# A streaming-encoder trunk on eight cores: down tiles split ahead of the last part, table loads moved, the end of the first gated part reordered

## The chip, the cores and the metric

The kernel runs on all 8 NeuronCores of one Trainium2 chip. Each core computes its own 128 of the 1024 positions, from a window of its own; the cores exchange nothing. The metric is the device time of the slowest core in microseconds.

## The reference

Four residual steps over x (1 x 1024 x 1024, float32), each on an RMS-normed h:

```python
x = x + conv_attn_mixer(h, ...)   # Conformer convolution and chunked attention
x = x + conv_ffn(h, ...)          # the first gated part, "ffn(0)"
x = x + gmlp_mixer(h, ...)        # "the gMLP"
x = x + conv_ffn(h, ...)          # "the last part", ffn(1)

def conv_ffn(h, w_gate, w_up, dw_w, dw_b, w_down):     # D_FF = 2816
    g = causal_dwconv(h @ w_gate, dw_w, dw_b)          # 3 taps
    return (jax.nn.silu(g) * (h @ w_up)) @ w_down

def gmlp_mixer(h, w_in, ...):
    u, v = jnp.split(jax.nn.gelu(h @ w_in), 2, axis=-1)
    v = layer_norm(v, ...)                             # then the masked 128 x 128 mixing
    return (u * sv) @ w_out
```

The RMS norm divides by the root of the mean square of x, so the root of a position can be multiplied in behind the product with the weights.

## The kernel before

**Weights and their splits.** Weights come from memory as a stream of NT tiles of 128 x 1024, two to a DMA, into `raw` (3 slots of two tiles). Up to tile T_GU = 110 each product is made of three passes: a weight is split into a high part `wh` (rounded, by ScalarE, `split(t)`, line 1082) and a low part `wl` (weight less high part, by VectorE, `low(t)`, line 1402, or by GpSimd, line 516, for every tile of ffn(0) and the gMLP's first half whose number leaves 2 when divided by 3), and the data likewise into `hx[:, k, 0]` and `hx[:, k, 1]`. The three passes are high by high, high by low, low by high (line 605). Splits run AHEAD = 5 tiles ahead of the product that needs them; `wh` and `wl` hold NW = 6 tiles. From T_GU on, weights are multiplied as they come, in float32 ("native", line 634 and 1064), out of a ring of 8 pairs, apart from the down tiles of ffn(1), which are split into `down_hi` and `down_lo` (lines 1320 and 1663; 3 buffers each). Their raw data come in pairs, two pairs at a time, by `load_down` in SP's queue; the load of pair j waits until `d_lo` (low parts made) has reached 2(j − 2) + 2. The code keeps no planner: each engine's queue is the order in which its instructions are written, and semaphores tie the queues together.

**A gated part.** `ffn(f)` runs over FB = 22 blocks of 128 hidden features. For each block TensorE makes the gate product and the up product of that block, then the down product of the block before (line 934 for f = 1); down(21) follows at the end. After block 0's gate product it makes the sum of squares (`norm_stats`); ScalarE makes the root from it (`norm_root`: Ln and Exp, from the ROOTS table set), then loads the SILU set (line 1307). VectorE multiplies the root by a mask (`norm_live`, line 1632). A block's chain is: tG = gate product times root (VectorE, line 1673), tap 2 as an Identity activation (ScalarE, 1330), two more taps (VectorE, 1677 and 1679), Silu (ScalarE, 1334), tU = up product times root (1681), hid = tU times tC (VectorE, 1654), its high part (ScalarE, `hidden_high`, 1314), its low part (VectorE, `hidden_low`, 1658), then TensorE's down product. In ffn(0) the splits of coming tiles stand between these steps. In ffn(1) the splits of down tile b + 1 stand at the end of block b, and those of down tile 0 ahead of block 0.

**From ffn(0) to the gMLP.** The last two down products of ffn(0) are down(20) and down(21). As each 256 columns of the result are complete, VectorE adds them to x (line 1700), ScalarE makes hx's high part and the square (lines 1281 and 1285, `norm_high`, after a load of the ROOTS set, line 1344), VectorE the low part (1624, `norm_low`), GpSimd sums the squares (570). The gMLP's v half (tiles T_GV = 94 on) is made in four column groups of four tiles; in group 0 TensorE waits for n_lo of both k of a tile before it starts the tile.

**From the gMLP to the last part.** The gMLP's output (T_GO) is made in 8 tiles m; for each VectorE adds the result to x (line 1743), ScalarE makes hf and the square (1388 and 1392), GpSimd sums. The two products of block 0 of ffn(1) take up hf as it comes; the products for the residual (line 953) and block 1 stand between them and down(0).

Of the kernel before, what the change touches and what calls it, by code (L numbers as in the profile page):

```python
# [20 lines left out]
ALU = mybir.AluOpType  # L21
# [8 lines left out]
KB = D // P  # L30
# [55 lines left out]
DRING = 2  # L86

DHALF = 3


def on_pool(t):
# [22 lines left out]
def ffn_tiles(t0, b):  # L114

    g = t0 + (3 * b - 1 if b else 0)
    return g, g + 1, t0 + (3 * b + 4 if b < FB - 1 else 3 * FB - 1)
# [35 lines left out]
def program(nc, xw, wstream, params, bias, bsp, wsp, hbias, live, out):  # L153
    with ExitStack() as ctx:
# [135 lines left out]
        def down_raw(b):  # L290

            return down_pairs(b // 2)[:, b % 2 * 1024:(b % 2 + 1) * 1024]
# [3 lines left out]
        def bank(i, c0=0, c1=HALF):  # L296
            return PS[i // 2][:, i % 2 * HALF + c0:i % 2 * HALF + c1]
# [52 lines left out]
        def col(c):  # L350
            return par[:, c:c + 1]
# [249 lines left out]
        def _(pe):  # L601
# [397 lines left out]
            for c in range(4):  # L999
                for q in range(4):  # L1000
                    t = T_GV + 4 * c + q
                    pe.wait_ge(*low_ready(t))
                    if c == 0:
                        pe.wait_ge(n_lo, KB + 2 * q + 2)
                    if q == 0 and c >= 2:

                        pe.wait_ge(vg_out, 2 * c - 2)
                    for i in range(2):
                        for kk in range(2):
                            k, tok = 2 * q + kk, slice(2 + i * P, 2 + (i + 1) * P)  # L1010
                            cols = slice(kk * HALF, (kk + 1) * HALF)
                            mm = passes(bank(2 * (c % 2) + i), (hx[:, k, 0, tok], hx[:, k, 1, tok]),
                                        (wh[:, t % NW, cols], wl[:, t % NW, cols]), q == 0 and kk == 0, q == 3 and kk == 1)
                    mm.then_inc(w_used, 1)
                    if c == 0 and q == 3:
                        norm_stats(2)
                    if c == 1 and q == 0:

                        pe.wait_ge(st_exp, 4)
                        for i in range(2):  # L1020
                            mm = pe.matmul(bank(4, 264 + 2 * i, 265 + 2 * i), rstdN[:, 2 + i * P:2 + (i + 1) * P], ident[:, 0:1],
                                           start=True, stop=True)
                        mm.then_inc(rv_done, 1)
# [47 lines left out]
        def _(act):  # L1071
# [220 lines left out]
            for m in range(KB):  # L1292
                split(T_OUT + m + AHEAD)
                norm_high(1, m, 0)
                if m == 5:
# [2 lines left out]
                    act.activation(wsum[:, :, 2:], rows, ACT.Copy).then_inc(wsum_in, 1)  # L1298
                    act.activation(wsum[:, :, 0:2], rows[:, :, P - 2:P], ACT.Copy).then_inc(wsum_in, 1)

            def ffn(f):
                t0 = (T_FFN0, T_FFN1)[f]
                g0, up_n = ffn_cols(f)
                gate_n = MIX - g0
                b0 = FB * f
                norm_root(2 * f + 1)
                act.preload_act_table_set(SILU)

                def hidden_high(b):
                    act.wait_ge(hid, b0 + b + 1)  # L1310
                    if b >= 2:

                        act.wait_ge(w_used, ffn_tiles(t0, b - 2)[2] + 1)
                    act.activation(hidh[:, b % 2, 0:up_n], tU[:, b % 2, 0:up_n], ACT.Copy).then_inc(hid_hi, 1)

                def down_high(b):

                    act.wait_ge(dn_in[b // 2 % DRING], 16 * (b // 2 // DRING) + 16)
                    act.wait_ge(w_used, ffn_tiles(T_FFN1, b - DHALF)[2] + 1 if b >= DHALF else T_GU)
                    act.activation(down_hi[b % DHALF], down_raw(b), ACT.Copy).then_inc(d_hi, 1)  # L1320

                if f:
                    down_high(0)
                for b in range(FB):
                    tg_, tu_, td_ = ffn_tiles(t0, b)
                    dw = C_DW + 4 * (b0 + b)
                    if f == 0:
                        split(tg_ + AHEAD)
                    act.wait_ge(g_out, b0 + b + 1)
                    act.activation(tC[:, b % 2, 0:up_n], tG[:, b % 2, 2:2 + up_n], ACT.Identity, scale=col(dw + 2), bias=col(dw + 3)).then_inc(g_tap2, 1)  # L1330
                    if f == 0:
                        split(tu_ + AHEAD)
                    act.wait_ge(g_tap0, b0 + b + 1)
                    act.activation(tC[:, b % 2, 0:up_n], tC[:, b % 2, 0:up_n], ACT.Silu).then_inc(g_silu, 1)
                    if f == 0 and b:
                        split(tu_ + 1 + AHEAD)
                    hidden_high(b)
                    if f and b < FB - 1:
                        down_high(b + 1)
                if f == 0:  # L1340
                    split(t0 + 3 * FB - 1 + AHEAD)

            ffn(0)
            act.preload_act_table_set(ROOTS)
            for m in range(KB):
                norm_high(2, m, X_OUT)

# [38 lines left out]
            for m in range(KB):  # L1386
                act.wait_ge(x_add, X_FFN0 + m + 1)
                act.activation(hf[:, m, :], x[:, m, OWN:MIX], ACT.Copy, scale=col(NORM_G[3] + m)).then_inc(n_hi, 1)
                if m >= 3:
                    act.wait_ge(n_sum, (KB - 1) * 2 + m - 2)  # L1390
                dst = sq[:, m % 2, OWN:MIX] if m else ssum[:, OWN:MIX]
                act.activation(dst, x[:, m, OWN:MIX], ACT.Square).then_inc(n_sq, 1)
            ffn(1)
            act.wait_ge(m_done, KB // 2)
            act.activation(result[:, 0:HALF], bank(4), ACT.Copy).then_inc(out_ready[0], 1)
# [2 lines left out]
        def _(dve):  # L1398
# [237 lines left out]
            for m in range(KB):  # L1636
# [3 lines left out]
                low(T_OUT + m + AHEAD)  # L1640
                norm_low(1, m)

            def ffn(f):
                t0 = (T_FFN0, T_FFN1)[f]
                g0, up_n = ffn_cols(f)
                gate_n = MIX - g0
                b0 = FB * f
                norm_live(2 * f + 1)

                def hidden(b):  # L1650
                    U = tU[:, b % 2, 0:up_n]
                    dve.wait_ge(up_out, b0 + b + 1)
                    dve.wait_ge(g_silu, b0 + b + 1)
                    dve.tensor_tensor(U, U, tC[:, b % 2, 0:up_n], ALU.mult).then_inc(hid, 1)

                def hidden_low(b):
                    dve.wait_ge(hid_hi, b0 + b + 1)
                    dve.tensor_tensor(hidl[:, b % 2, 0:up_n], tU[:, b % 2, 0:up_n], hidh[:, b % 2, 0:up_n].bitcast(F32), ALU.subtract).then_inc(hid_lo, 1)  # L1658

                def down_low(b):  # L1660

                    dve.wait_ge(d_hi, b + 1)
                    dve.tensor_tensor(down_lo[b % DHALF], down_raw(b), down_hi[b % DHALF].bitcast(F32), ALU.subtract).then_inc(d_lo, 1)

                if f:
                    down_low(0)

                for b in range(FB):
                    tg_, tu_, td_ = ffn_tiles(t0, b)
                    dw = C_DW + 4 * (b0 + b)  # L1670
                    G, C, U = tG[:, b % 2, 0:gate_n], tC[:, b % 2, 0:up_n], tU[:, b % 2, 0:up_n]
                    dve.wait_ge(w_used, tg_ + 1)
                    dve.tensor_tensor(G, bank(b % 2, 0, gate_n), rstdN[:, g0:MIX], ALU.mult).then_inc(g_out, 1)  # L1673
                    if f == 0:
                        low(tg_ + AHEAD)
                    dve.wait_ge(g_tap2, b0 + b + 1)
                    dve.scalar_tensor_tensor(out=C, in0=tG[:, b % 2, 1:1 + up_n], scalar=col(dw + 1), in1=C, op0=ALU.mult, op1=ALU.add).then_inc(g_tap1, 1)  # L1677
                    dve.wait_ge(g_tap1, b0 + b + 1)
                    dve.scalar_tensor_tensor(out=C, in0=tG[:, b % 2, 0:up_n], scalar=col(dw), in1=C, op0=ALU.mult, op1=ALU.add).then_inc(g_tap0, 1)
                    dve.wait_ge(w_used, tu_ + 1)  # L1680
                    dve.tensor_tensor(U, bank(2 + b % 2, 0, up_n), rstdN[:, g0 + 2:MIX], ALU.mult).then_inc(up_out, 1)
                    if f == 0:
                        low(tu_ + AHEAD)
                    hidden(b)
                    if f == 0 and b:
                        low(tu_ + 1 + AHEAD)
                    hidden_low(b)
                    if f and b < FB - 1:
                        down_low(b + 1)
                if f == 0:  # L1690
                    low(t0 + 3 * FB - 1 + AHEAD)
# [49 lines left out]
            for m in range(KB):  # L1741
                dve.wait_ge(w_used, T_GO + 2 * m + 2)
                dve.tensor_tensor(x[:, m, OWN:MIX], x[:, m, OWN:MIX], bank(m % 2, 0, OWN + 2), ALU.add).then_inc(x_add, 1)
            ffn(1)
            dve.wait_ge(w_used, NT)
            dve.tensor_copy(result[:, HALF:D], bank(5)).then_inc(out_ready[1], 1)
# [96 lines left out]
```

## Time and profile before

| what | value |
|---|---|
| runs, us | 684.16, 653.59, 654.43 (median 654.43) |
| the profiled execution, us | 653.86 |
| its span (slowest core, core 6), us | 652.1 |
| spans of the cores, us | 648.6 to 652.1 |
| mean granted TensorE clock of the cores | 0.994 to 0.997 |
| TensorE matmuls busy | 632.3 us, 97% of the span |
| VectorE busy | 392.6 us, 60% |
| ScalarE busy | 311.5 us, 48% |
| GpSimd busy | 110.8 us, 17% |
| DMA, mean | 186 GB/s |

The profiled execution's time is the whole launch, the span what lies between the first and the last instruction of the core. PE is TensorE, DVE VectorE, ACT ScalarE, POOL GpSimd, SP the engine that issues the DMAs. An engine's busy share is an average over stages; granted clock is the share of full speed that TensorE had. In a timeline, the bracket tells how long the engine stood idle before the row and which instruction released it. The sections of the kernel lie like this: the convolution and attention up to some 230 us, ffn(0) from 230.67 to 421.9 us, the gMLP up to 533 us, ffn(1) up to 649 us.

### The profile page before, as it was taken

The page shows a single profiled execution, that of the slowest core. Times are in us where ns is not written, and L with a number is a line of the kernel's source. Part 1 is how long each engine was busy: PE and PEld are TensorE (multiplying, and loading weights), DVE is VectorE, ACT ScalarE, POOL GpSimd, SP SyncE. Part 2 cuts the span into 40 slices and gives each one's busy share as a digit, 9 for nine tenths or more (in the row PEclk, how much of TensorE's full clock was granted, in tenths as well). Part 3 has the DMA queues.
Part 4 walks back from the last instruction along what each step waited for, and adds up shares of the span by engine and source line. Part 5 has one row for each costly group of instructions (what it writes and reads, how often), then busy time and mean ns, then how long its engine had stood idle before and what let it go on. Part 6 is the DMA issues. An engine that isn't in the chain of part 4 may idle for free.

```text
span 652.1 us, 11644 instructions; the slowest of 8 cores (648.6 to 652.1 us)
## 1 busy us (share of the span) xinstructions
PE 632.3 (97%) x4693; PEld 597.2 (92%) x4693; DVE 392.6 (60%) x780; ACT 311.5 (48%) x535; POOL 110.8 (17%) x122
## 2 busy tenths in 40 slices
PE   3999999999999999999999999899999998999998
PEld 2889999988889999999999999888899998999996
DVE  3687899975774868555555555656134105665664
ACT  4645554326553765554555554676321124444343
POOL 0000000100000437444444422343000010000000
PEclk9999999998999999999999999999999998999999
DMA  8673313203342556555555599535387795999920
GB/s 246 197 241 129 130 65 106 86 1 79 87 161 67 194 194 202 194 187 194 190 170 169 182 293 345 202 130 193 130 262 261 257 309 185 312 328 337 329 69 32
DMA packets 21668, 121.43 MB, mean 186 GB/s; under 512 B 2272, under 2 KB 5600, under 8 KB 8432
## 3 DMA queue, kind: packets, MB, share of 16 engines
q1 hardware_dynamic: 21616, 120.70, 55.9%
q8 instruction: 37, 0.61, 0.4%
q14 instruction: 15, 0.12, 0.1%
HBM read 120.17 MB, written 0.52 MB: 185 GB/s over the span
## 4 chain that ended last, share of the span: by engine, by line
PE 83%; DVE 11%; ACT 3%; DMA 1%; issue 1%; SPq 0%; ACTq 0%; DVEq 0%
PE ps L605 48%; PE ps L634 16%; DVE acc L1479 5%; PE ps L934 5%; PE ps L1064 4%; PE ps L863 3%; PE ps L659 2%; DVE wl L1402 2%; PE ps L841 2%; DMA xnew<-xw 1%; PE ps L1035 1%; ACT rk L1179 1%; DVE kraw L1495 1%; DVE kl L1503 1%; ACT wh L1082 0%
## 5 line engine op out<-in xcount | busy, mean ns | idle before, releaser
L605 PE MATMUL ps<-hx,wh 128*128 128x258 f32 (+1 forms) x704 | 127.3, 282 | 0.0
L1082 ACT ACTIVATE wh<-raw 128x1024 fp32r<-128x1024 f32 x110 | 114.7, 1052 | 25.0 <-PE ps L605 19.7
L1402 DVE TENSOR_TENSOR wl<-raw,wh 128x1024 fp32r<-128x1024 f32 x83 | 105.2, 1274 | 21.5 <-ACT wh L1082 21.5
L605 PEld LDWEIGHTS ps<-hx,wh 128*128 128x128 f32 x704 | 108.7, 189 | 0.1
L605 PE MATMUL ps<-hx,wl 128*128 128x258 f32 (+1 forms) x352 | 99.0, 281 | 0.0
L516 POOL TENSOR_TENSOR wl<-raw,wh 128x1024 fp32r<-128x1024 f32 x27 | 65.1, 2411 | 122.1 <-ACT wh L1082 122.1
L634 PEld LDWEIGHTS ps<-hf,ring 128*128 128x128 f32 x704 | 82.9, 193 | 1.5
L634 PE MATMUL ps<-hf,ring 128*128 128x130 f32 (+1 forms) x704 | 83.4, 277 | 0.0
L605 PEld LDWEIGHTS ps<-hx,wl 128*128 128x128 f32 x352 | 66.7, 189 | 0.0
L1330 ACT ACTIVATE tC<-tG,par 128x256 f32<-128x256 f32 (+1 forms) x44 | 24.1, 547 | 76.0 <-DVE tG L1673 76.0
L605 PE MATMUL ps<-hhB,wh 128*128 128x288 f32 (+2 forms) x128 | 45.0, 352 | 10.6 <-DVE hlB L1419 10.4
L605 PE MATMUL ps<-hidh,wh 128*128 128x256 f32 x176 | 49.9, 283 | 0.6 <-DVE hidl L1658 0.6
L605 PE MATMUL ps<-hidh,wl 128*128 128x256 f32 x176 | 49.8, 283 | 0.0
L1479 DVE SCALAR_TENSOR_TENSOR acc<-a,par,acc 128x258 f32<-128x258 f32 x120 | 49.7, 480 | 0.0
L605 PE MATMUL ps<-hidl,wh 128*128 128x256 f32 x176 | 49.4, 280 | 0.0
L1673 DVE TENSOR_TENSOR tG<-ps,rstdN 128x258 f32<-128x258 f32 (+1 forms) x44 | 15.8, 358 | 44.2 <-PE ps L605 44.0
L605 PE MATMUL ps<-wh,hx 128*128 128x512 f32 x128 | 41.0, 397 | 1.4 <-DVE hx L1624 1.4
L605 PE MATMUL ps<-hlB,wh 128*128 128x288 f32 (+2 forms) x128 | 39.1, 306 | 0.0
L605 PE MATMUL ps<-hhB,wl 128*128 128x288 f32 (+2 forms) x128 | 39.1, 306 | 0.0
L1677 DVE SCALAR_TENSOR_TENSOR tC<-tG,par,tC 128x256 f32<-128x256 f32 (+1 forms) x44 | 21.6, 491 | 26.5 <-ACT tC L1330 26.5
L605 PEld LDWEIGHTS ps<-hhB,wh 128*128 128x128 f32 x128 | 24.6, 192 | 13.4 <-issue 11.5
L605 PEld LDWEIGHTS ps<-hidh,wh 128*128 128x128 f32 x176 | 33.1, 188 | 0.8 <-DVE hidl L1658 0.8
(226 smaller groups left out, 1335.8 us busy)
## 6 DMA issues: line engine op xcount, KB each, us to landing
raw<-wstream SPq DMA_DIRECT2D x70, 1024.0 KB, 5.4
ring<-wstream SPq DMA_DIRECT2D x28, 1024.0 KB, 10.1
bm<-bias SPq DMA_DIRECT2D x16, 320.0 KB, 3.0
ringd<-wstream SPq DMA_DIRECT2D x5, 1024.0 KB, 8.0
xold<-xw SPq DMA_DIRECT2D x2, 896.0 KB, 13.0
xnew<-xw SPq DMA_DIRECT2D x4, 384.0 KB, 8.1
x<-xw SPq DMA_DIRECT2D x8, 129.0 KB, 2.9
raw<-wstream SPq DMA_DIRECT2D x2, 512.0 KB, 8.3
```

Source lines behind the costliest of these rows:

```text
L516: pool.tensor_tensor(wl[:, t % NW, :], raw[:, t // 2 % ND, t % 2 * 1024:(t % 2 + 1) * 1024], wh[:, t % NW, :].bitcast(F32), ALU.subtract). ...
L605: mm = pe.matmul(out, a_, b_, start=first and i == 0, stop=last and i == 2)
L634: mm = pe.matmul(out, native(n)[:, half * 1024 + k * P:half * 1024 + (k + 1) * P], hf[:, k, c0:], start=k == 0, stop=k == KB - 1)
L863: mm = pe.matmul(o[:, c0:c0 + P + h], vf[:, 1 + own + b, f], pt[own][:, b, c0:c0 + P + h], start=b == 0, stop=b == blocks - 1)
L934: mm = pe.matmul(bank(4 + i), h[:, b % 2, tok], w[b % DHALF][:, c], start=False, stop=b == FB - 1 and n_ == 2)
L1064: mm = pe.matmul(bank(m % 2, 0, OWN + 2), native(8 + m)[:, b * P:(b + 1) * P], u[:, b, :], start=b == 0, stop=b == GB - 1)
L1082: act.activation(wh[:, t % NW, :], raw[:, t // 2 % ND, t % 2 * 1024:(t % 2 + 1) * 1024], ACT.Copy).then_inc(w_hi, 1)
L1330: act.activation(tC[:, b % 2, 0:up_n], tG[:, b % 2, 2:2 + up_n], ACT.Identity, scale=col(dw + 2), bias=col(dw + 3)).then_inc(g_tap2, 1)
L1402: dve.tensor_tensor(wl[:, t % NW, :], raw[:, t // 2 % ND, t % 2 * 1024:(t % 2 + 1) * 1024], wh[:, t % NW, :].bitcast(F32), ALU.subtract).t ...
L1479: dve.scalar_tensor_tensor(out=acc[:, m, :], in0=a[:, m, k:k + MIX], scalar=col(C_CONVW + m * TAPS + k), in1=acc[:, m, :], op0=ALU.mult, o ...
L1673: dve.tensor_tensor(G, bank(b % 2, 0, gate_n), rstdN[:, g0:MIX], ALU.mult).then_inc(g_out, 1)
L1677: dve.scalar_tensor_tensor(out=C, in0=tG[:, b % 2, 1:1 + up_n], scalar=col(dw + 1), in1=C, op0=ALU.mult, op1=ALU.add).then_inc(g_tap1, 1)
```

## The change

Seven edits. TensorE: in group 0 of the gMLP's v half it waits for each k of a tile, not for both at once. ScalarE: `down_high` becomes a function of its own, and tiles 0 and 1 are called behind m = 3 and m = 4 of the gMLP output; the SILU set is loaded behind block 0's Identity activation, in both gated parts; in the last block of ffn(0), split(97) stands behind `hidden_high`, with the load of the ROOTS set ahead of it. VectorE: `down_low` likewise; in the last block of ffn(0), low(96) and low(97) stand behind `hidden_low`. What is computed stays the same, and no DMA is added.

```diff
+DOWN_EARLY = (3, 4)
...
@@ TensorE, the gMLP's v half
                     pe.wait_ge(*low_ready(t))
-                    if c == 0:
-                        pe.wait_ge(n_lo, KB + 2 * q + 2)
...
                     for i in range(2):
                         for kk in range(2):
                             k, tok = 2 * q + kk, slice(2 + i * P, 2 + (i + 1) * P)
+                            if c == 0 and i == 0:
+                                pe.wait_ge(n_lo, KB + k + 1)
...
@@ ScalarE
                 norm_root(2 * f + 1)
-                act.preload_act_table_set(SILU)
...
-                if f:
-                    down_high(0)
...
                     act.activation(tC[:, b % 2, 0:up_n], tG[:, b % 2, 2:2 + up_n], ACT.Identity, scale=col(dw + 2), bias=col(dw + 3)).then_inc(g_tap2, 1)
+                    if b == 0:
+                        act.preload_act_table_set(SILU)
...
-                    if f == 0 and b:
+                    if f == 0 and 0 < b < FB - 1:
                         split(tu_ + 1 + AHEAD)
                     hidden_high(b)
-                    if f and b < FB - 1:
+                    if f == 0 and b == FB - 1:
+                        act.preload_act_table_set(ROOTS)
+                        split(tu_ + 1 + AHEAD)
+                    if f and 0 < b < FB - 1:
                         down_high(b + 1)
...
             ffn(0)
-            act.preload_act_table_set(ROOTS)
...
                 act.activation(dst, x[:, m, OWN:MIX], ACT.Square).then_inc(n_sq, 1)
+                if m in DOWN_EARLY:
+                    down_high(DOWN_EARLY.index(m))
...
@@ VectorE
-                if f:
-                    down_low(0)
...
-                    if f == 0:
+                    if f == 0 and b < FB - 1:
                         low(tu_ + AHEAD)
                     hidden(b)
-                    if f == 0 and b:
+                    if f == 0 and 0 < b < FB - 1:
                         low(tu_ + 1 + AHEAD)
                     hidden_low(b)
-                    if f and b < FB - 1:
+                    if f == 0 and b == FB - 1:
+                        low(tu_ + AHEAD)
+                        low(tu_ + 1 + AHEAD)
+                    if f and 0 < b < FB - 1:
                         down_low(b + 1)
...
                 dve.tensor_tensor(x[:, m, OWN:MIX], x[:, m, OWN:MIX], bank(m % 2, 0, OWN + 2), ALU.add).then_inc(x_add, 1)
+                if m in DOWN_EARLY:
+                    down_low(DOWN_EARLY.index(m))
```

## Rows read from the trace of the kernel before

Core 6, the slowest. Columns of a timeline: start us, us, engine, line, operation, out<-in, shapes, xcount, [idle before <-releaser].

**Rows 1.** What TensorE (PE) waited for: total us, times, longest
```profile
PE ps L934 <- DVE hidl L1658: 1.8, 1, 1.8
PE ps L605 <- DVE hx L1624: 1.4, 1, 1.4
PE ps L841 <- DVE prob L1588: 1.2, 1, 1.2
...
PE ps L605 <- DVE hidl L1658: 0.6, 1, 0.6
```

**Rows 2.** Windows: busy us by engine, then PEclk, DMA share, GB/s
```profile
160.00:162.00 2.00, 2.00 (x11) 2.00 (x10) 1.34 (x5) 2.00 (x5) 0.00 (x0) 0.50 0.70 170
542.00:544.40 2.40, 0.63 (x6) 0.43 (x4) 1.49 (x5) 1.16 (x4) 0.00 (x0) 1.00 0.01 3
...
546.00:548.00 2.00, 2.00 (x10) 1.90 (x9) 1.39 (x5) 0.67 (x2) 0.00 (x0) 0.50 0.00 0
```

**Rows 3.** TensorE's timeline, start of the last part (start, us)
```profile
538.89 3.74 PE L634 MATMUL ps<-hf,ring 128*128 128x130 f32 x32
544.46 0.50 PE L934 MATMUL ps<-wl,hidh 128*128 128x512 f32 x1 [1.83 <-DVE hidl L1658]
...
551.08 0.48 PE L934 MATMUL ps<-wl,hidh 128*128 128x512 f32 x1
...
552.56 3.74 PE L634 MATMUL ps<-hf,ring 128*128 128x130 f32 x32
556.05 0.48 PE L934 MATMUL ps<-wl,hidh 128*128 128x512 f32 x1
```

**Rows 4.** The chain that ended last, start of the last part
```profile
537.81 1.28 ACT L1307
539.11 1.06 ACT wl L1320
540.26 1.23 DVE wl L1663
```

**Rows 5.** VectorE's timeline, start of the last part
```profile
537.83 0.30 DVE L1632 TENSOR_TENSOR rstdN<-rstdN,liveB 128x130 f32<-128x130 f32 x1 [4.03 <-ACT rstdN L1096]
...
541.41 0.28 DVE L1673 TENSOR_TENSOR tG<-ps,rstdN 128x130 f32<-128x130 f32 x1
...
544.11 0.29 DVE L1658 TENSOR_TENSOR hidl<-tU,hidh 128x128 fp32r<-128x128 f32 x1 [0.38 <-ACT hidh L1314]
```

**Rows 6.** ScalarE's timeline, start of the last part
```profile
541.73 0.49 ACT L1330 ACTIVATE tC<-tG,par 128x128 f32<-128x128 f32 x1 [1.56 <-DVE tG L1673]
543.03 0.31 ACT L1334 ACTIVATE tC<-tC 128x128 f32<-128x128 f32 x1 [0.81 <-DVE tC L1679]
```

**Rows 7.** VectorE in the gMLP output, m = 3 (every m alike)
```profile
519.18 0.29 DVE L1743 TENSOR_TENSOR x<-x,ps 128x130 f32<-128x130 f32 x1 [3.29 <-PE ps L1064]
```

**Rows 8.** TensorE at the turn: first gMLP matmul, then the sum
```profile
423.28 0.47 PE L605 MATMUL ps<-wh,hx 128*128 128x512 f32 x1 [1.41 <-DVE hx L1624]
...
434.51 0.59 PE L914 MATMUL ps<-ssum,ones 128*128 128x256 f32 x2
```

**Rows 9.** ScalarE's timeline at the turn to the gMLP
```profile
417.23 0.42 ACT L1314 ACTIVATE hidh<-tU 128x256 fp32r<-128x256 f32 x1 [0.81 <-DVE tU L1654]
...
419.31 1.28 ACT L1344 ACT_TABLE_LOAD   x1
420.61 0.51 ACT L1281 ACTIVATE hx<-x,par 128x256 fp32r<-128x256 f32 x1
```

**Rows 10.** VectorE's timeline at the turn to the gMLP
```profile
416.78 0.42 DVE L1654 TENSOR_TENSOR tU<-tU,tC 128x256 f32<-128x256 f32 x1
...
421.15 0.90 DVE L1624 SCALAR_TENSOR_TENSOR hx<-x,par,hx 128x256 fp32r<-128x256 f32 x1 [0.66 <-ACT hx L1281]
...
422.30 0.83 DVE L1624 SCALAR_TENSOR_TENSOR hx<-x,par,hx 128x256 fp32r<-128x256 f32 x1
```

**Rows 11.** VectorE in the first output projection: one low part
```profile
225.45 3.02 DVE L1402 TENSOR_TENSOR wl<-raw,wh 128x1024 fp32r<-128x1024 f32 x1
```

More of the change, by code:

```diff
@@ L1299, in _, with down_high @@
                     act.activation(wsum[:, :, 0:2], rows[:, :, P - 2:P], ACT.Copy).then_inc(wsum_in, 1)
+            def down_high(b):
+                act.wait_ge(dn_in[b // 2 % DRING], 16 * (b // 2 // DRING) + 16)
+                act.wait_ge(w_used, ffn_tiles(T_FFN1, b - DHALF)[2] + 1 if b >= DHALF else T_GU)
+                act.activation(down_hi[b % DHALF], down_raw(b), ACT.Copy).then_inc(d_hi, 1)
             def ffn(f):
@@ L1314, in hidden_high @@
                     act.activation(hidh[:, b % 2, 0:up_n], tU[:, b % 2, 0:up_n], ACT.Copy).then_inc(hid_hi, 1)
[L1316 to L1320, printed above, removed]
-                if f:
-                    down_high(0)
                 for b in range(FB):
@@ L1641, in _, with down_low @@
                 norm_low(1, m)
+            def down_low(b):
+                dve.wait_ge(d_hi, b + 1)
+                dve.tensor_tensor(down_lo[b % DHALF], down_raw(b), down_hi[b % DHALF].bitcast(F32), ALU.subtract).then_inc(d_lo, 1)
             def ffn(f):
@@ L1658, in hidden_low @@
                     dve.tensor_tensor(hidl[:, b % 2, 0:up_n], tU[:, b % 2, 0:up_n], hidh[:, b % 2, 0:up_n].bitcast(F32), ALU.subtract).then_inc(hid_lo, 1)
-                def down_low(b):
-                    dve.wait_ge(d_hi, b + 1)
-                    dve.tensor_tensor(down_lo[b % DHALF], down_raw(b), down_hi[b % DHALF].bitcast(F32), ALU.subtract).then_inc(d_lo, 1)
-                if f:
-                    down_low(0)
                 for b in range(FB):
```

## The prediction

> **What bounds the kernel now.** I read the shares of the page first: TensorE's matmuls fill 97% of the span, and no other engine comes near. So only two things can move the time: the places where TensorE stands still, and the stretches where its clock is low. The next view is what TensorE waited for [rows 1]. The reader is to see how short it is. Apart from the wait for data at the very start, which this change does not touch, three of the waits belong to stretches that it edits: 1.8 us before the first down product of the last part (line 934), 1.4 us before the first gMLP product (line 605, for hx), and 0.6 us before the last down product of the first gated part (line 605, for hidl). The wait of 1.2 us in the attention stands outside the change and is used below for comparison only.
>
> The third view is the granted clock in windows around the 1.8 us wait [rows 2]. During the wait and before it the clock is 1.00 (2.4 GHz), and soon after it, at 546 to 548 us, it is 0.50 (1.2 GHz). TensorE is busy there, but at half speed, and no wait shows it. The timeline of TensorE gives its price [rows 3]. At full clock one block takes 556.05 − 551.08 = 4.97 us (six down matmuls and 32 gate and up matmuls). The block that begins after the wait, at 544.46, lasts until 551.08, 6.62 us. So the low clock costs 6.62 − 4.97 = 1.65 us. And its first matmul could have begun earlier: 32 gate and up matmuls take 556.05 − 552.56 = 3.49 us from start to start, so those begun at 538.89 leave the array free at 542.38, and the wait costs 544.46 − 542.38 = 2.08 us. The place as a whole is worth 3.73 us.
>
> The chain that ended last says what stands ahead of the wait [rows 4]: ScalarE's table load (1.28 us), the high part of the first down tile (1.06 us), then VectorE's low part of it (1.23 us). None of the three is needed by the gate branch of block 0, yet all stand ahead of it in the two queues.
>
> **The change, part by part.** First, the start of the last part (ffn(1)). Ahead of block 0, down_high(0) on ScalarE and down_low(0) on VectorE are gone, and the table load now stands behind the Identity activation. VectorE multiplies rstdN at 537.83 for 0.30 us and then, instead of waiting for the down tile, makes tG at once. Taking the 0.03 us that such neighbours need, that is 538.16 instead of 541.41 [rows 5]. tG takes 0.28 us, the Identity follows 0.04 us later and takes 0.49 us [rows 6]: its end is 538.97. Then the table load: 538.99 to 540.27. VectorE's two taps run beside it; between the Identity's end and the Silu before stand 543.03 − 542.22 = 0.81 us, less than the load with its hand-overs (1.32 us), so the load now ends last and the Silu begins at 540.29. From the Silu's start to the end of hidl are 544.40 − 543.03 = 1.37 us, which gives 541.66, and TensorE can start 0.06 us later, at 541.72. It is busy until 542.38. The wait is gone with 0.66 us to spare, and what ends last there is TensorE's own gate and up work of block 1. With the wait I take the low clock away too, since the clock is 1.00 right up to the wait [rows 2]. Gain: 2.08 + 1.65 = 3.73 us. The bounds are 2.08 us if the clock falls all the same, and none if the wait stays.
>
> A rule speaks against this step. In this trace ScalarE's table load costs its 1.28 us and nothing around it: the down tile's activation starts 0.02 us after its end [rows 4]. The Trainium skill (ScalarE: Activation LUTs, section What ACT_TABLE_LOAD costs) counts a drain of some 1.38 us on top of each switch. By that rule the Silu would begin at 541.67, hidl would end at 543.04, and TensorE would still wait 0.72 us.
>
> Where the removed work goes. down_high(0), down_high(1) and the two down_low stand behind m = 3 and m = 4 of the gMLP output now; from block 1 on the order is as before. Each output tile there takes 3.58 us of TensorE, of which VectorE uses 0.29 and then stands idle 3.29 us [rows 7]. The added 1.23 us can start some 2.0 us after the addition (the two short activations and the 1.06 us high part go ahead), so it ends after about 3.2 us, before the next addition. If it were late, TensorE would still not see it, because tile m + 2 alone needs bank m % 2 again. Behind the two on ScalarE wait only hf and the square of the next m, due a whole tile later; GpSimd's sums wait for those. The down pair was queued by SP ahead of the gMLP output, so the added wait for its DMA should find it landed. Cost: 0, at most one late tile of the seven that have slack. No DMA is added. SP gains: its load of the third down pair waited for d_lo to reach 2, which happened inside ffn(1), with two native pairs queued behind it; now it passes early. Ring slots still free by TensorE's progress, so a few transfers move forward into a stretch where the DMA engines moved next to nothing [rows 2].
>
> Second, the turn from ffn(0) to the gMLP. In block 21 the product hid now stands ahead of low(96) on VectorE, and hidden_high ahead of split(97) on ScalarE. VectorE's hid at 416.78 moves forward by the low tile that stood before it (1.23 us as in [rows 4], less 0.10 us of overlap), to 415.65 [rows 10], hidh from 417.23 to 416.10 [rows 9]. So hidl ends near 417.0, before down(20) is done, and the 0.6 us wait [rows 1] is gone. But this isn't the gain: what decides is when hx is ready. After hidh ends (416.52) ScalarE loads the table (to 417.82) and splits tile 97 (to 418.90), VectorE's low(97) follows (418.94 to 420.17), and only then, from 420.08, come the residual additions, which stand behind it in VectorE's queue. One addition (0.41 us) later hx(0) can start, at 420.53; before it was 420.61, because the table load ended then [rows 9]. So the whole of norm_low moves by 0.08 us: from 421.15 to 421.07 for m = 0, ending at 421.97, and from 422.30 to 422.22 for m = 1, ending at 423.05 [rows 10]. One stall simply becomes another cause.
>
> What pays is the finer wait on TensorE. Forty-eight matmuls took 434.51 − 423.28 = 11.23 us [rows 8], 0.234 us each, so three take 0.70 and a tile of twelve 2.81 us. Before, the tile began at 423.28 and the next at 426.09. Now the first three begin at 421.97 + 0.15 = 422.12, the second three at 423.05 + 0.15 = 423.20, and the other six follow: 423.20 + 3 × 0.70 = 425.31. Gain: 0.78 us. Bounds: 0 (below that if VectorE is late, see the rivals), and 0.81 + 0.6, if everything moved by the old wait. hx(2) and hx(3) are made well before 425.3, at some 0.9 us each. The later low(97) frees a slot of raw 1.8 us later for SP; tiles 102 and 103, which come there, are needed after 434.51, over ten microseconds on.
>
> Third, the first block of ffn(0): the table load goes behind its Identity as well, so split and Identity come earlier by 1.28 us and the second split later. TensorE waited for nothing there [rows 1] and the chain to hidl becomes shorter. Cost: 0, and at worst some tenths.
>
> **The sum.** 3.73 + 0.78 = 4.51 us. The profiled execution took 653.86 us (its span of 652.1 us and 1.8 us around it), which gives 649.35. It lies 0.57 us under the median of the runs shown, 654.43; from there it would be 649.92. I take 649.6.
>
> **The rivals.**
> A: the clock falls at the turn. TensorE's stall there becomes two: some 1.0 us, three matmuls, then 0.4 us. For it: in the attention a stall of 1.2 us [rows 1] was followed by a clock of 0.50 [rows 2]. Against: the present 1.4 us stall at the turn [rows 1] has no such price; its 48 matmuls ran at full speed [rows 8]. Price 1.65 us, as measured at the other place: 651.3.
> B: the Silu chain of ffn(1) is late all the same, since the table load now stands inside it. It decides from 0.66 us of lateness. With a second load's length (1.28 us) TensorE waits 0.62 us: 650.2, and 651.9 if the clock falls with it. Against: the 0.02 us in [rows 4]. The skill's rule above gives 650.3.
> C: slower. The place is VectorE's queue at the turn, where low(96) and low(97) now stand ahead of the residual additions. An instruction like them took 3.02 us instead of 1.23 [rows 4, 11], 1.79 us more, while GpSimd made a low part of its own. If that struck low(96), low(97) and the first norm_low, hx would be 5.4 us late, and less the 0.8 us of slack that low(96) has, 4.6 us. The turn would lose 4.6 − 0.78, and after such a stall the clock falls (1.65 us): 5.5 us lost against 3.73 gained, 655.4. It decides from 2.9 us of lateness. Against: GpSimd's own tile 98 is split after tile 97, so it starts when low(97) is almost done. The Trainium skill (GPSIMD Engine Reference, section Specifications) names the interface that GpSimd shares with VectorE; by that rule such lateness needs GpSimd at work.
> D: the change doesn't take away the low clock: it falls in ffn(1) for a reason other than the wait. Then 651.3.
>
> **How the numbers follow.** Forecast, 649.6: 0.74. A: 0.10. B: 0.07. C: 0.03. D: 0.06. The range 648.2 to 652.4 holds the forecast with half a microsecond to a microsecond on either side for what runs differ by, and A, B and D; it leaves out C and part of what executions scatter. A measurement of this kernel can tell about 2% from no change, 13 us. No case reaches that, all of these being within 1% of the time before: faster 0.01, same 0.97, slower 0.02.
>
> **What would show it.** Right: TensorE's wait of 1.8 us at line 934 is gone, the clock in the first blocks of ffn(1) is 1.00, the time from the residual products to the third block's down product is shorter by 3.7 us, the Silu of block 0 begins right at the end of the table load, VectorE shows two low parts inside the gMLP output without a wait of TensorE, and at the turn a stall of about 1.1 us and one of 0.4 us stand in place of 0.6 and 1.4. Wrong: a clock of 0.50 behind the turn (A), a wait for hidl at line 934 (B), low(96) or low(97) above 1.3 us (C), or a clock of 0.50 in ffn(1) without a wait before it (D).

## The result, and the profile after

| | median, us | lowest to highest | runs |
|---|---|---|---|
| before | 654.48 | 653.59 to 684.16 | 4 |
| changed | 650.23 | 649.92 to 650.64 | 4 |

The ratio is 0.994, 95% interval 0.992 to 0.9959: 4.25 us less, a gain clear of the scatter and far under 2%. I had forecast 649.6. The time before of 684.16 comes from a disturbed run; the ratio leaves it out.

The slowest core of the changed kernel's profile is core 1 (span 648.5 us). What its TensorE waited for, to be set against [rows 1] (total us, times, longest; the first row is the wait at the very start, which the change does not touch):

```profile
PE ps L607 <- DVE hlB L1424: 10.9, 1, 10.9
PE ps L607 <- DVE hx L1629: 1.9, 1, 1.9
PE ps L843 <- DVE prob L1593: 1.2, 1, 1.2
```

The 1.8 us wait before the first down product is gone, and so is the 0.6 us wait for hidl. But the wait for hx at the turn has grown from 1.4 to 1.9 us, and it is one wait, not the two that I had forecast. TensorE at the start of the last part, against [rows 3]:

```profile
538.98 3.74 PE L636 MATMUL ps<-hf,ring 128*128 128x130 f32 x32
542.48 0.48 PE L936 MATMUL ps<-wl,hidh 128*128 128x512 f32 x1
...
547.46 0.48 PE L936 MATMUL ps<-wl,hidh 128*128 128x512 f32 x1
...
552.43 0.48 PE L936 MATMUL ps<-wl,hidh 128*128 128x512 f32 x1
```

From the gate and up matmuls of block 1 to down(2) are 552.43 − 538.98 = 13.45 us; before, 556.05 − 538.89 = 17.16 us. That is 3.71 us, and no bracket stands in front of a row. ScalarE and VectorE there, against [rows 5, 6]:

```profile
538.58 0.49 ACT L1329 ACTIVATE tC<-tG,par 128x128 f32<-128x128 f32 x1 [0.69 <-DVE tG L1676]
539.09 1.28 ACT L1331 ACT_TABLE_LOAD   x1
540.38 0.31 ACT L1335 ACTIVATE tC<-tC 128x128 f32<-128x128 f32 x1
```

```profile
541.46 0.29 DVE L1668 TENSOR_TENSOR hidl<-tU,hidh 128x128 fp32r<-128x128 f32 x1 [0.37 <-ACT hidh L1321]
```

The Silu begins 0.01 us after the load ends, hidl is done at 541.75, and TensorE is busy until 542.48. The early down tile stands in the gMLP output, against [rows 7]:

```profile
519.28 0.29 DVE L1749 TENSOR_TENSOR x<-x,ps 128x130 f32<-128x130 f32 x1 [3.29 <-PE ps L1066]
521.19 1.22 DVE L1651 TENSOR_TENSOR wl<-raw,wl 128x1024 fp32r<-128x1024 f32 x1 [1.62 <-ACT wl L1307]
522.86 0.29 DVE L1749 TENSOR_TENSOR x<-x,ps 128x130 f32<-128x130 f32 x1 [0.45 <-PE ps L1066]
```

VectorE is still idle for 0.45 us before the next addition, and that addition waits for TensorE, as before. The split costs nothing there. The transfers moved forward as forecast: from 542 to 548 us the DMA engines were busy for at most 0.01 of the time before, and for 0.96 or more in the changed kernel.

At the turn VectorE, GpSimd and TensorE show where the forecast failed (against [rows 8, 10]):

```profile
412.85 0.43 DVE L1676 TENSOR_TENSOR tG<-ps,rstdN 128x258 f32<-128x258 f32 x1 [2.39 <-PE ps L607]
...
419.46 1.23 DVE L1407 TENSOR_TENSOR wl<-raw,wh 128x1024 fp32r<-128x1024 f32 x1 [0.81 <-ACT wh L1084]
420.60 0.75 DVE L1706 TENSOR_TENSOR x<-x,ps 128x256 f32<-128x256 f32 x2
421.60 1.60 DVE L1629 SCALAR_TENSOR_TENSOR hx<-x,par,hx 128x256 fp32r<-128x256 f32 x1 [0.25 <-ACT hx L1283]
```

```profile
420.45 2.46 POOL L518 TENSOR_TENSOR wl<-raw,wh 128x1024 fp32r<-128x1024 f32 x1 [6.88 <-ACT wh L1084]
```

```profile
423.34 0.47 PE L607 MATMUL ps<-wh,hx 128*128 128x512 f32 x1 [1.91 <-DVE hx L1629]
...
434.61 0.59 PE L916 MATMUL ps<-ssum,ones 128*128 128x256 f32 x2
```

The first norm_low took 1.60 us, where it had taken 0.90. GpSimd's low part of tile 98 runs from 420.45 to 422.91 and lies over nearly all of it. Before, that low part began at 419.38 and only its last 0.6 us met the instruction. The kernel before, core 6:

```profile
412.45 0.43 DVE L1673 TENSOR_TENSOR tG<-ps,rstdN 128x258 f32<-128x258 f32 x1 [2.34 <-PE ps L605]
```

```profile
419.38 2.39 POOL L516 TENSOR_TENSOR wl<-raw,wh 128x1024 fp32r<-128x1024 f32 x1 [6.21 <-ACT wh L1082]
422.21 0.64 POOL L570 TENSOR_TENSOR ssum<-ssum,sq 128x256 f32<-128x256 f32 x1 [0.44 <-ACT sq L1285]
```

The ends say more than the lengths. In the kernel before, GpSimd's two instructions end at 421.77 and 422.85, and the two norm_low that began under them [rows 10] at 422.05 and 423.13: 0.28 us later both times. In the changed kernel the two ends are 422.91 and 423.20, 0.29 us apart. So norm_low is not slowed in proportion; it does not end before the GpSimd instruction that began ahead of it.

Two lengths sum the places up. "The turn" runs from VectorE's tG of block 21 to TensorE's sum of squares of the gMLP; "the start" from TensorE's first residual product to down(2). Each is the same on all cores to 0.03 us, unless the clock falls in it.

| kernel | turn, us | start, us |
|---|---|---|
| before | 22.06 | 18.95 |
| changed | 21.75 (23.27 on 2 of 8 cores) | 15.23 |

Together 0.31 + 3.72 = 4.03 us, of 4.25 measured; runs of one kernel differ by as much as is left. Between the places nothing moved: from ffn(0)'s sum of squares to the turn are 178.8 to 178.9 us on every core of both kernels, and from the turn to the start 102.59 us on every core. So the table move in the first block of ffn(0) cost nothing, as forecast.

The 23.27 are a fallen clock. Core 4 of the changed kernel, windows over the turn (busy us by engine, then granted clock, DMA share, GB/s):

```profile
420.00:422.00 2.00, 1.94 (x5) 1.59 (x6) 2.00 (x6) 1.72 (x5) 1.23 (x2) 0.60 0.77 324
422.00:424.00 2.00, 2.00 (x6) 1.53 (x5) 2.00 (x6) 1.94 (x6) 1.57 (x4) 0.55 0.03 8
424.00:426.00 2.00, 2.00 (x10) 1.63 (x9) 1.52 (x3) 1.93 (x4) 1.71 (x3) 1.00 0.00 0
```

The clock there is 0.5 (1.2 GHz) for most of two windows, whose means are 0.60 and 0.55, and the turn is 1.52 us longer on cores 4 and 6. They were not the slowest cores of the run.

### The profile page after: what moved, and what is told of

Its sections match the earlier page's. It is cut to its first block, busy times and chain, and to the rows that moved or that the text cites. A ratio compares the mean times of both kernels' runs of the same rounds, so it can differ in the third digit from the quotient of the medians.

```text
span 648.5 us, 11644 instructions; the slowest of 8 cores (643.8 to 648.5 us)
## 1 busy us (share of the span) xinstructions
PE 629.8 (97%) x4693; PEld 595.3 (92%) x4693; DVE 391.9 (60%) x780; ACT 311.3 (48%) x535; POOL 111.7 (17%) x122
## 4 chain that ended last, share of the span: by engine, by line
PE 83%; DVE 11%; ACT 3%; DMA 2%; issue 1%; POOL 0%; SPq 0%; ACTq 0%; DVEq 0%
PE ps L607 47%; PE ps L636 17%; DVE acc L1484 5%; PE ps L936 5%; PE ps L1066 4%; PE ps L865 3%; DVE wl L1407 2%; PE ps L661 2%; PE ps L843 2%; DMA xnew<-xw 1%; PE ps L1037 1%; ACT rk L1181 1%; DMA wspr<-wsp 1%; DVE kraw L1500 1%; DVE kl L1508 1%
## 5 line engine op out<-in xcount | busy, mean ns | idle before, releaser
L636 PEld LDWEIGHTS ps<-hf,ring 128*128 128x128 f32 x704 | 81.6, 191 | 1.4
L607 PEld LDWEIGHTS ps<-hidl,wh 128*128 128x128 f32 x176 | 33.5, 191 | 0.0
```

What stands on the lines that cost most here:

```text
L607: mm = pe.matmul(out, a_, b_, start=first and i == 0, stop=last and i == 2)
L636: mm = pe.matmul(out, native(n)[:, half * 1024 + k * P:half * 1024 + (k + 1) * P], hf[:, k, c0:], start=k == 0, stop=k == KB - 1)
```

## The experiments

Theory: nearly all of the gain is the start of ffn(1), by the early down splits; at the turn only the finer wait pays, and the new order puts the first norm_low under GpSimd's low part. Rivals: the table moves are needed, the new order helps, the low clock has another reason than the stall.

The first four kernels of this section ran on a chip that granted 0.81 in long stretches of every core, so that the kernel before took 668.73 us there. I read their stages where the clock was 1.00 or 0.50, and ran the same four again on another chip (their second labels); times are from there.

**Early down splits alone** (before, with only this):

```diff
-                if f:
-                    down_high(0)
...
+                if m in DOWN_EARLY:
+                    down_high(DOWN_EARLY.index(m))
...
-                if f:
-                    down_low(0)
...
+                if m in DOWN_EARLY:
+                    down_low(DOWN_EARLY.index(m))
```

(In both engines the splits at the end of a block of ffn(1) then begin with block 1.)

> The kernel before with one edit: down tiles 0 and 1 are split behind m = 3 and m = 4 of the gMLP output; the SILU load stays ahead of block 0. Theory (the down split is what held the chain): the load runs 537.81 to 539.09 while VectorE makes tG, the Identity follows at 539.11, the Silu 0.81 us after its end at 540.41, hidl ends at 541.78, before TensorE is free at 542.38. The wait at line 934 is gone, the clock there is 1.00, and the whole 3.7 us is gained: 650.7. Rival (both moves are needed): a wait at line 934 stays, with 0.50 of clock behind it, and at most 2 us are gained, 652.4.

> The same kernel as down_only, hopefully on a chip that grants a clock of 1.00 through the long products, since the first of its runs had stretches at 0.81 in every core that hide 3 us of difference. Theory (the early down splits alone take away stall and low clock): down(2) comes 15.23 us after the first residual product on all eight cores, 18.95 before, and the time falls by 3.7 us against the kernel before. Rival (the SILU load behind the Identity is needed): less than 3 us in the stage.

The first time 665.85 us against 668.73, 2.9 us less where 3.7 were expected; at 0.81 the start took 15.24 to 16.33 us. The second time 650.56 against 654.25 us, ratio 0.9946 (0.9932 to 0.9961); the start takes 15.23 us on all eight cores, the turn 22.06. ScalarE there, core 0:

```profile
538.37 1.28 ACT L1315 ACT_TABLE_LOAD   x1
539.66 0.49 ACT L1330 ACTIVATE tC<-tG,par 128x128 f32<-128x128 f32 x1
540.96 0.31 ACT L1334 ACTIVATE tC<-tC 128x128 f32<-128x128 f32 x1 [0.81 <-DVE tC L1679]
```

The Identity follows the load at once, since tG was made beside the load, and the Silu begins 2.61 us after the end of the root's Exp; in the changed kernel 2.49 us. So moving the load gains 0.12 us of a chain that has 0.7 us to spare. This part alone is the whole gain of the start. The rival, that both moves are needed, fell.

**SILU load moved alone** (in both gated parts):

```diff
-                act.preload_act_table_set(SILU)
...
+                    if b == 0:
+                        act.preload_act_table_set(SILU)
```

> The kernel before with one edit: the SILU load stands behind block 0's Identity in both gated parts; down tile 0 is still split ahead of block 0. Theory: the high part runs 537.81 to 538.85, the low part to 540.15, tG to 540.35, Identity to 540.88, the load to 542.18, and hidl ends at 543.57: TensorE starts 1.25 us later than it could instead of 2.08, so the stall gives 0.83 us. Whether the low clock goes with a stall of this size is open: by the theory that the stall's length decides, some cores keep 1.00 and some fall to 0.50, as behind the 1.2 us stall of the attention: 652 to 653.6. Rival (the clock falls for another reason): 0.50 on all eight cores as before, 653.6.

> The same kernel as silu_only, on a chip at 1.00. The stall is 0.9 us instead of 1.8. Theory (a short stall keeps the clock): no core shows 0.50 behind it, down(2) comes after 16.42 us, 2.5 us less than before, as on the two cores that were undisturbed the first time. Rival (the place, not the length, decides): 0.50 on most cores, 18.1 us.

The first time 668.36 us against 668.73. The second time 651.97 against 654.25, ratio 0.9963 (0.9948 to 0.9978). The wait is 0.91 us, and TensorE's timeline shows no slow block behind it (core 0):

```profile
537.38 3.74 PE L636 MATMUL ps<-hf,ring 128*128 128x130 f32 x32
542.03 0.50 PE L936 MATMUL ps<-wl,hidh 128*128 128x512 f32 x1 [0.91 <-DVE hidl L1666]
...
547.02 0.48 PE L936 MATMUL ps<-wl,hidh 128*128 128x512 f32 x1
```

From down(0) to down(1) are 4.99 us, as at full clock, on all eight cores; the start takes 16.41 us. I had left open whether the clock falls behind a stall of this size, and expected it on some cores; it fell on none of the eight, neither time. So half of the stall brought two thirds of the gain, 2.54 us, because the low clock went with it. This edit and the early splits don't add up: either takes most of the same 3.7 us.

**Finer wait alone:**

```diff
-                    if c == 0:
-                        pe.wait_ge(n_lo, KB + 2 * q + 2)
...
+                            if c == 0 and i == 0:
+                                pe.wait_ge(n_lo, KB + k + 1)
```

> The kernel before with one edit: TensorE waits for each k in group 0 of the gMLP's v half. Theory (the finer wait is the only thing that pays at the turn): the first matmul starts 0.15 us after the first low part of hx instead of the second, so near 422.2, three matmuls, a short wait, and from the first gMLP matmul's old start to the sum of squares 0.7 us are gained: 653.8. Rival (what pays is the order of the last block): under 0.2 us from this edit alone.

> The same kernel as fine_only, on a chip at 1.00. The turn takes 21.31 us again. Its stall in ffn(1) is that of the kernel before, 1.8 us, 0.75 us earlier in time. Theory (a stall of 1.8 us brings the clock to 0.50 wherever it comes): 18.95 us to down(2) on all cores. Rival (whether the clock falls also depends on when the stall comes): 17.3 us on some cores, as the first time on all.

The turn takes 21.31 us on all eight cores both times, 0.75 us less than before. The first time 668.74 us against 668.73, so no gain showed in the time there. The second time 653.16 against 654.25 us, ratio 0.9985 (0.9976 to 0.9994). Both statements on the turn held. On the clock the theory, 18.95 us on all cores, fell, and the rival held: the stall in ffn(1) is the same 1.8 us, but in the profile only cores 4 and 6 have the low clock behind it, and the other six take 17.32 us. Core 0, then core 4:

```profile
541.08 0.50 PE L934 MATMUL ps<-wl,hidh 128*128 128x512 f32 x1 [1.83 <-DVE hidl L1658]
...
546.07 0.48 PE L934 MATMUL ps<-wl,hidh 128*128 128x512 f32 x1
```

```profile
543.98 0.50 PE L934 MATMUL ps<-wl,hidh 128*128 128x512 f32 x1 [1.84 <-DVE hidl L1658]
...
550.59 0.48 PE L934 MATMUL ps<-wl,hidh 128*128 128x512 f32 x1
```

4.99 us on the one, 6.61 on the other, with the same stall and the same program. In the profile of the kernel before it was 6.6 on all eight. A stall of this size may bring the clock down or not. How often it does can be counted from the mean clock of each core in every execution, which is 1.000 only where the clock fell nowhere: on that chip 10 of 160 for the kernel before, 28 of 80 with the finer wait. So the clock does not always fall in the kernel before either, and with the finer wait it fell less often. The stall comes 0.75 us earlier there; that this is the reason is not shown.

**Both edits of the turn alone** (finer wait, and the new order in the last block of ffn(0)):

> The kernel before with the two edits at the turn (finer wait, new order in the last block of ffn(0)), the start of ffn(1) as before. Theory (the new order moves hx's first low part under GpSimd's low part of tile 98, which stretches it to 1.6 us from 0.9): TensorE stands still once, for 1.9 us, the gain at the turn is 0.3 us, less than in the run with the finer wait alone, and the clock falls behind it on some cores: 654.2 to 655. Rival (the new order helps): 0.8 us or more gained, one wait of 1.1 us, 653.7.

> The same kernel as turn_only, on a chip at 1.00. The turn takes 21.75 us where the clock stays and 23.3 where it falls behind the stall of 1.9 us, on one to three of the eight cores, and the first norm_low takes 1.6 us. The time is within 1 us of the kernel before. Rival: it gains the 0.8 us of the forecast.

The first time 670.06 us against 668.73. The second time 654.02 against 654.25, ratio 0.9998 (0.9988 to 1.0008): no gain that could be measured. The turn takes 21.74 us on seven cores and 23.29 on one, both times. With the order the turn is 0.43 us longer than without it. VectorE and GpSimd on core 0:

```profile
420.16 1.60 DVE L1628 SCALAR_TENSOR_TENSOR hx<-x,par,hx 128x256 fp32r<-128x256 f32 x1 [0.24 <-ACT hx L1283]
```

```profile
419.02 2.46 POOL L518 TENSOR_TENSOR wl<-raw,wh 128x1024 fp32r<-128x1024 f32 x1 [6.89 <-ACT wh L1084]
```

**The changed kernel again, without the new order, and with two later places for the low parts.** All on one chip:

> The changed kernel once more, so that the next three can be set against it on one chip. The stage at the turn, from VectorE's tG of block 21 to the sum of squares of the gMLP, takes 21.75 us as in its first profile (22.06 in the kernel before), and the start of ffn(1), from the first residual product to down(2), 15.23 us (18.95 before).

> The changed kernel with the last block of ffn(0) in its old order (splits of tiles 96 and 97 ahead of hid, ROOTS load behind tile 98's split); the finer wait and the early down splits stay. Theory (the new order costs more than it gives): the stage at the turn takes 21.31 us, 0.44 us less than in the changed kernel, in stalls of 0.6 and 0.3 us, and the clock keeps 1.00 or 0.81 there, never 0.50. Rival (the order helps once the wait is fine): over 21.75 us.

The old order again, against the changed kernel (the conditions on b are put back with it):

```diff
-                        act.preload_act_table_set(ROOTS)
-                        split(tu_ + 1 + AHEAD)
...
+            act.preload_act_table_set(ROOTS)
...
-                        low(tu_ + AHEAD)
-                        low(tu_ + 1 + AHEAD)
```

> The changed kernel with tile 98 split behind the eight steps of hx on ScalarE, and its low part behind the sums of squares on GpSimd. Theory (GpSimd's low part stretches VectorE's first norm_low from 0.5 to 1.6 us): that instruction takes 0.5 us, TensorE's stall falls from 1.9 to 0.8 us and the stage from 21.75 to 20.7 us. Rival (the first norm_low is slow for itself, or for ScalarE beside it): it stays at 1.4 us or more and the stage at 21.5 or more.

Against the changed kernel (ScalarE, then GpSimd):

```diff
-                if f == 0:
-                    split(t0 + 3 * FB - 1 + AHEAD)
...
                 norm_high(2, m, X_OUT)
+            split(T_GV - 1 + AHEAD)
...
-            for t in range(T_FFN0, T_GV):
+            for t in range(T_FFN0, T_GV - 1):
...
                 norm_sum(2, m)
-            for t in range(T_GV, T_GU - AHEAD):
+            for t in range(T_GV - 1, T_GU - AHEAD):
```

> As late98, and VectorE makes the low part of tile 97 behind the third norm_low instead of ahead of the residual additions. Theory (the additions wait only for low(97) in VectorE's queue): they start as down(21) completes its first bank, 1.3 us earlier; TensorE has no stall at the turn, the stage takes 19.7 us, 2.1 us less than in the changed kernel and 2.4 less than before: this should beat both kernels. Rival (something else ends last there, such as the load of tiles 102 and 103, freed later, or the third and fourth norm_low behind the moved low part): a stall of 0.5 us or more appears in the same stage.

Against the kernel with tile 98 late (VectorE):

```diff
                         low(tu_ + AHEAD)
-                        low(tu_ + 1 + AHEAD)
...
                     norm_low(2, m - 1)
+                if m == 3:
+                    low(T_GV - 2 + AHEAD)
```

| kernel | median, us | ratio to before (95%) | turn, us | start, us |
|---|---|---|---|---|
| before | 653.97 | | | |
| changed, again | 649.73 | 0.9941 (0.9928 to 0.9954) | 21.74 (23.27 on 2 cores) | 15.23 |
| without the new order | 649.37 | 0.9935 (0.9923 to 0.9947) | 21.31 | 15.24 |
| tile 98 late | 648.97 | 0.9930 (0.9917 to 0.9943) | 20.61 | 15.23 |
| tiles 97 and 98 late | 648.21 | 0.9919 (0.9903 to 0.9935) | 19.75 | 15.23 |

In the stage all four fell where the theory put them, to 0.1 us. In the total times their intervals overlap, so the order of the four rests on the stage. With tile 98 late, VectorE and GpSimd show it (core 3):

```profile
421.03 0.48 DVE L1628 SCALAR_TENSOR_TENSOR hx<-x,par,hx 128x256 fp32r<-128x256 f32 x1 [0.25 <-ACT hx L1283]
```

```profile
410.61 2.39 POOL L518 TENSOR_TENSOR wl<-raw,wh 128x1024 fp32r<-128x1024 f32 x1 [6.23 <-ACT wh L1084]
422.08 5.67 POOL L572 TENSOR_TENSOR ssum<-ssum,sq 128x256 f32<-128x256 f32 x7 [9.08 <-ACT sq L1287]
```

The same norm_low, behind the same instructions, takes 0.48 us when GpSimd is idle and 1.60 us under its low part. It starts 8.74 us after tG in both, and ScalarE runs the same activations beside it in both. The DMA engines are not the cause: it took 1.59 us on a core where their share was 0.06 meanwhile (both edits of the turn, first run) and 0.48 us on one where it was 1.01 (tile 98 late). So GpSimd's instruction is the cause. In the last kernel the additions no longer wait behind low(97) (core 0):

```profile
419.30 0.75 DVE L1704 TENSOR_TENSOR x<-x,ps 128x256 f32<-128x256 f32 x2 [0.67 <-PE ps L607]
420.30 0.48 DVE L1628 SCALAR_TENSOR_TENSOR hx<-x,par,hx 128x256 fp32r<-128x256 f32 x1 [0.25 <-ACT hx L1283]
```

```profile
421.14 0.28 PE L607 MATMUL ps<-hidh,wl 128*128 128x256 f32 x1
421.25 0.40 PE L607 MATMUL ps<-wh,hx 128*128 128x512 f32 x1
```

VectorE waits for TensorE again, and TensorE goes from down(21) to the gMLP without a stall. This version has the lowest time of the chip's runs, 1.5 us below the changed kernel; the two intervals overlap, but the stage is 2.0 us shorter on every core.

## Why the prediction was right, and where it was not

**The start of ffn(1).** Forecast 3.73 us, measured 3.72. Counted from the start of block 1's products (538.89 before, 538.98 after), every instant came within 0.02 us. hidl's end lies 0.73 us ahead of the end of TensorE's work; by the forecast 542.38 − 541.66 = 0.72. Rival B, a Silu that is late because of the load, did not come: the Silu begins 0.01 us after the load. The drain that the Trainium skill (ScalarE: Activation LUTs, section What ACT_TABLE_LOAD costs) counts on top of a load does not show in this trace, before (0.02 us to the next activation) or after (0.01 us).

**Which part did it.** The prediction priced the table move and the early splits as one step. The runs tell them apart: the early splits give all of it alone, the table move gives 2.5 us alone and nothing on top.

**The low clock.** The size, 1.65 us, was right for the profile of the kernel before, where all eight cores had it; with the same stall and no fall the start takes 17.32 us, 1.63 less. But I took it for the price of the stall. It is what such a stall can bring: with the finer wait alone the stall was the same and two of eight cores paid. That the term came out whole is in part luck of the execution that was profiled.

**The early splits inside the gMLP output.** Forecast 0, measured 0.

**The turn.** Forecast 0.78 us, measured 0.31. The step that failed is "the whole of norm_low moves by 0.08 us". Neither its start nor its length came so. Counted from tG, it starts 8.75 us later in the changed kernel (421.60 − 412.85), 8.70 before (421.15 − 412.45) and 8.62 by the forecast: 0.05 us later instead of 0.08 earlier. I had put hid at 415.65 on the old scale, and it came 3.33 us after tG, at 415.78, since it follows tU on VectorE. The larger miss is the length. I had given norm_low the 0.90 us that it had before, though GpSimd's low part of tile 98 had moved over it, and it took 1.60. The trace of the kernel before held the answer: norm_low ended 0.28 us after GpSimd's instruction. By the forecast's own times the split of tile 98 ends near 419.9 instead of 419.30, so that instruction near 422.3 and norm_low near 422.6, not 421.97; that is an estimate made afterwards, and on the old scale it came at 422.80. I had weighed this mechanism as rival C, for other instructions and against the argument that GpSimd starts when low(97) is almost done, without asking what comes next on VectorE. The Trainium skill (GPSIMD Engine Reference, section Specifications) says that GpSimd shares its SBUF interfaces with VectorE and names instructions with two SBUF inputs; norm_low has two, x and hx's high part, and by that rule the trace agrees. The finer wait is worth the 0.75 us that I gave it; the new order loses 0.43 of it, although it did take away the wait of 0.6 us for hidl. So the gain and the loss of the turn were both there, and the second had no term in the sum.

**The total.** 649.6 was forecast and 650.23 measured. Of the 0.63 us, 0.47 are the turn; the rest is within what executions differ by.

**Rival A** came in part: behind the one stall of 1.9 us the clock fell to 0.5 on two of eight cores, with a loss of 1.52 us, and they weren't the slowest. D did not come: no core of the changed kernel has a low clock in the first blocks of ffn(1). C's size was also added up wrongly: its own terms, 5.5 us lost against 3.73 gained, give 655.6 from the profiled execution, not 655.4.

## What to carry to other kernels

Put a price on a moved instruction with its neighbours of the new place, on the other engines too: 0.48, 0.90 and 1.60 us were the same instruction. Where an engine feeds the critical one after a turn, only what the critical engine needs next should stand in its queue; the low part of tile 97, due 8 us later (three tiles of 2.81 us), could stand behind. And read a stall with what follows it: the block behind the 1.8 us wait cost nearly as much again, in a view that shows no wait.

## What the runs showed of the hardware

Wherever one of the first three norm_low began under a GpSimd instruction, it ended 0.27 to 0.30 us after that instruction, on every core of the twelve profiles in which it happens. Its length came to 0.53, 0.83, 0.90, 0.95 or 1.60 us by that, for work that takes 0.48 us when GpSimd is idle.

In ffn(1) a stall of 0.9 us left the clock at 1.00 on all eight cores, and so did one of 1.4 us at the turn. One of 1.8 us brought it to 0.50 on eight, eight, two, two and none of eight cores in five profiles, one of 1.9 us on one or two. But in the attention of the kernel before 1.2 us were enough on four of eight cores. So the length of a stall does not decide alone, and what else does was not settled.

On one chip the clock stood at 0.81 in long stretches of dense matmuls. Core 0 of the first run with the finer wait (windows as above):

```profile
486.00:488.00 2.00, 2.00 (x17) 2.00 (x16) 0.00 (x0) 0.00 (x0) 0.00 (x0) 0.81 0.60 254
492.00:494.00 2.00, 2.00 (x21) 2.00 (x19) 0.56 (x3) 0.00 (x0) 0.00 (x0) 1.00 0.27 107
```

That is neither of the two levels, 1.2 and 2.4 GHz, and it costs matmuls: 17 instead of 21 in 2 us. In the profiled executions on the other chips the same stretches ran at 1.00. The Trainium skill (TensorE: Matmul & The Clock Gate, section Seeing it yourself) names a limiter at 13/16, which is 0.81, for dies with three or more busy cores; on the one chip the trace agrees, in the profiled executions on the others, with the same eight cores busy, it does not.
